# Another order for the first and last gathers of expert rows, a new split of the last sixteen sums, one pause less in a normalisation

### What is the reference?

```python
def one_block(xb):
    q = (xb @ w_query).reshape(PEER_BLOCK, PEER_HEADS, 2, D_SUBKEY)
    s = jnp.einsum('nhpd,pkd->nhpk', q, sub_keys).astype(jnp.float32)
    top_s, top_i = lax.top_k(s, TOPK)
    ...
    best_s, best_j = lax.top_k(cand_s, TOPK)
    experts = jnp.take_along_axis(cand_e, best_j, axis=-1)
    gates = jax.nn.softmax(best_s, axis=-1)
    act = jax.nn.gelu(jnp.einsum('nd,nhkd->nhk', xb, expert_down[experts]), approximate=False)
    coef = (gates * act.astype(jnp.float32)).astype(xb.dtype)
    return jnp.einsum('nhk,nhkd->nd', coef, expert_up[experts])
```

### Which lines change?

It does four things. The first six up rows are asked for between down rows 9 to 14, and no longer after down rows 16 to 21. In the last step the rows k = 0 to 7 take the up slots and k = 8 to 15 the down slots, asked for in the order 0, 8, 1, 9, and so on to 7, 15; before, the even k took up slots and the odd k down slots, asked for in the order of k. TensorE sums 8 of the last 16 rows and no longer 6. And one pause between the mean square and the root in the layer norm of the second and third tile group is gone.

```diff
--- before.py
+++ after.py
@@ -70,7 +70,7 @@
                       "weigh": TOPK * 8 - LEAD + 15}
 
 
-PE_SHARE = [0] * 6 + [8] * 2 + [6] * 13 + [12] * 3 + [TOPK] * 11 + [6]
+PE_SHARE = [0] * 6 + [8] * 2 + [6] * 13 + [12] * 3 + [TOPK] * 11 + [8]
 
 
 def by_pe(u):
@@ -115,14 +115,11 @@
 U_AT = places(lambda u: u % U_EARLY if u // TOPK < LATE else u % U_LATE)
 
 
-IN_DOWN, LAST_UP = {}, U_AT[EVENTS - TOPK:]
-for _j in range(TOPK // 2):
-    _even, _down = EVENTS - TOPK + 2 * _j, EVENTS - TOPK // 2 + _j
-    U_AT[_even] = LAST_UP[_j]
-for _j in range(TOPK // 2):
-    _odd, _down = EVENTS - TOPK + 2 * _j + 1, EVENTS - TOPK // 2 + _j
-    U_AT[_odd] = (U_LATE + D_AT[_down][0], D_AT[_down][1] + 1, None)
-    IN_DOWN[_odd] = _down
+IN_DOWN = EVENTS - TOPK // 2
+for _u in range(IN_DOWN, EVENTS):
+    U_AT[_u] = (U_LATE + D_AT[_u][0], D_AT[_u][1] + 1, _u)
+
+FIRST_UP = 9
 
 
 
@@ -851,8 +848,8 @@
                 slot, use, before = U_AT[u]
                 if before is None and slot // 2 < MORE:
                     consumed(pool, max(n for n in range(len(CHUNKS)) if CHUNK_AT[n][0] == NW + slot // 2))
-                if u in IN_DOWN:
-                    pool.wait_ge(s_dotted, IN_DOWN[u] + 1)
+                if u >= IN_DOWN:
+                    pool.wait_ge(s_dotted, before + 1)
                 elif before is not None:
                     if by_pe(before):
                         pool.wait_ge(s_psum, PE_BEFORE[before] + 1)
@@ -865,10 +862,16 @@
 
             for u in range(LEAD):
                 down_row(u)
-            for u in range(EVENTS):
+                if 0 <= u - FIRST_UP < U_EARLY:
+                    up_row(u - FIRST_UP)
+            for u in range(EVENTS - TOPK):
                 if u + LEAD < EVENTS:
                     down_row(u + LEAD)
+                if u >= U_EARLY:
+                    up_row(u)
+            for u in range(EVENTS - TOPK, IN_DOWN):
                 up_row(u)
+                up_row(u + TOPK // 2)
 
 
         @block.tensor
@@ -1753,8 +1756,6 @@
                     dve.drain()
                     mean_square(x, 4, s_lnv)
                     yield "part"
-                    if g:
-                        yield "part"
                     r = reciprocal_root(s_lns, before + c + 1, 4)
                     nc.vector.scalar_tensor_tensor(out=x, in0=x, scalar=r, in1=table(g, "gv", ""), op0=ALU.mult, op1=ALU.mult)
                     yield "part"
```

### What did one profiled run look like?

The page is one execution under the profiler, slowest core; times in us unless marked ns, Lnnn a source line. Parts: engine busy times, 40 slices in busy tenths (PEclk is TensorE's granted clock), DMA queues, the critical chain, the costliest instruction groups (busy, mean ns, idle before and its releaser), DMA issues.

```text
span 2245.3 us, 24689 instructions
## 1 busy us (share of the span) xinstructions
PE 1784.9 (79%) x7798; PEld 1220.0 (54%) x7798; DVE 1549.2 (69%) x3441; ACT 548.2 (24%) x1178; POOL 1291.1 (58%) x1197
## 2 busy tenths in 40 slices
PE   4989889888996958968789868874886677687785
PEld 2779778767884736745577336753553222232231
DVE  1221486898788677678787667778688886776655
ACT  1140123764111221146220311201222321221120
POOL 0020176666556645667756556656667677767773
PEclk8999989999998978989886778997998899899998
DMA  9998789998999999999999999999999999999997
GB/s 347 416 316 327 279 338 414 411 330 320 372 403 363 397 381 364 393 395 344 377 407 407 353 392 396 412 399 352 412 389 376 351 396 409 393 409 408 409 409 283
DMA packets 216770, 844.75 MB, mean 376 GB/s; under 512 B 26560, under 2 KB 32888, under 8 KB 195137
## 3 DMA queue, kind: packets, MB, share of 16 engines
q0 software_dynamic: 167168, 605.66, 69.8%
q1 hardware_dynamic: 35044, 215.27, 24.5%
q10 hardware_dynamic: 14428, 22.24, 2.8%
HBM read 826.01 MB, written 16.80 MB: 375 GB/s over the span
## 4 chain that ended last, share of the span: by engine, by line
PE 35%; DMA 22%; DVE 15%; POOL 12%; issue 7%; DVEq 4%; ACT 3%; ACTq 1%; SPq 0%; POOLq 0%
PE bank L906 13%; DMA gather_ring<-in_expert_down,expert_numbers 13%; PE bank L897 9%; DMA gather_ring<-in_expert_up,expert_numbers 6%; POOL gather_ring L861 5%; PE bank L1253 5%; POOL gather_ring L842 5%; DVE gather_ring L1995 4%; DVE expert_sums L2026 2%; PE bank L1120 2%; DMA v_tokens<-in_expert_up,expert_numbers 2%; DVE score_scratch L1899 1%; DVEq L2008 1%; ACTq L1305 1%; DMA finish_row<-x_tiles 1%
## 5 line engine op out<-in xcount | busy, mean ns | idle before, releaser
L842 POOL DMA_INDIRECT gather_ring<-in_expert_down,expert_numbers x510 | 590.2, 1157 | 493.3 <-DVE expert_dots L1995 251.2
L1253 PE MATMUL bank<-gather_ring,coef_diagonals 128*128 128x512 f32 x1080 | 589.1, 686 | 294.9 <-DMA gather_ring<-in_expert_up,expert_numbers 188.8
L861 POOL DMA_INDIRECT gather_ring<-in_expert_up,expert_numbers x531 | 575.1, 1083 | 255.3 <-issue 141.0
L1995 DVE CUSTOM_DVE_ANT_0 gather_ring<-gather_ring,h_tiles 128x1024 f32<-128x1024 f32 x410 | 500.6, 1225 | 219.5 <-DMA gather_ring<-in_expert_down,expert_numbers 200.0
L1253 PEld LDWEIGHTS bank<-gather_ring,coef_diagonals 128*128 128x128 f32 x1080 | 217.4, 216 | 600.5 <-issue 470.9
L906 PE MATMUL bank<-hT,weight_chunks 128*128 128x256 f32 (+2 forms) x1952 | 361.8, 346 | 20.4 <-ACT hT L1331 8.7
L906 PEld LDWEIGHTS bank<-hT,weight_chunks 128*128 128x128 f32 x1952 | 332.4, 198 | 61.7 <-issue 40.9
L2026 DVE SCALAR_TENSOR_TENSOR expert_sums<-gather_ring,expert_coefs,expert_sums 128x1024 f32<-128x1024 f32 x257 | 330.4, 1286 | 16.0 <-DMA gather_ring<-in_expert_up,expert_numbers 8.2
L897 PE MATMUL bank<-weight_chunks,hT 128*128 128x256 f32 x896 | 203.6, 386 | 7.2 <-ACT qT L1338 7.2
L897 PEld LDWEIGHTS bank<-weight_chunks,hT 128*128 128x128 f32 x896 | 173.0, 195 | 39.2 <-issue 16.2
L1576 ACT ACTIVATE coef_diagonals<-identity,expert_coefs 128x128 f32<-128x128 f32 x312 | 109.7, 395 | 296.2 <-DVE expert_coefs L2006 136.1
(11 more groups left out here) (283 smaller groups left out, 2147.6 us busy)
## 6 DMA issues: line engine op xcount, KB each, us to landing
weight_chunks<-in_w_in SPq DMA_DIRECT2D x74, 1024.0 KB
weight_chunks<-in_w_query SPq DMA_DIRECT2D x19, 1024.0 KB
gather_ring<-in_w_ada SPq DMA_DIRECT2D x14, 1024.0 KB
weight_chunks<-in_w_out SPq DMA_DIRECT2D x11, 1024.0 KB
weight_chunks<-in_w_ada SPq DMA_DIRECT2D x10, 1024.0 KB
gather_ring<-in_w_in SPq DMA_DIRECT2D x10, 1024.0 KB
weight_chunks<-in_w_branch_a SPq DMA_DIRECT2D x9, 1024.0 KB
weight_chunks<-in_w_branch_b SPq DMA_DIRECT2D x9, 1024.0 KB
```

The lines of the kernel that those rows point to most:

```text
L842: pool.indirect_dma_start(out=d_row(slot), out_offset=None, in_=down, in_offset=bass.IndirectOffsetOnAxis(ap=expert[:, t, h * TOPK + k:h * ...
L861: pool.indirect_dma_start(out=u_row(slot), out_offset=None, in_=up, in_offset=bass.IndirectOffsetOnAxis(ap=expert[:, t, h * TOPK + k:h * T ...
L1253: mm = nc.tensor.matmul(bank[6 + half], diag[:, n % 8, :], u_row(slot)[:, half * 512:(half + 1) * 512], start=(u == PE_TILE[t][0]), stop=( ...
L1995: nc.vector.tensor_tensor_reduce(out=row, in0=row, in1=x, scale=1.0, scalar=0.0, op0=ALU.mult, op1=ALU.add, accum_out=dots[:, m % 2, k:k + ...
```

### What were the times without the change?

| | us |
|---|---|
| median of 3 runs | 2242.29 |
| lowest, highest | 2240.47, 2247.15 |
| the profiled execution | 2247.15 |
| its span in the profile | 2245.3 |
| busy: TensorE matmul / VectorE / GpSimd / ScalarE | 1784.9 / 1549.2 / 1291.1 / 548.2 |
| mean busy share of the 16 DMA engines | 9 tenths or more in nearly all of 40 slices |
| moved by DMA | 844.75 MB, mean 376 GB/s |

### Faster or slower?

Slower: a run takes 0.64% more time than it did.

The changed kernel took 2262.68 us (median of 10 runs, 2257.1 to 2275.98), the kernel before 2250.82 us on the same chip in the same rounds (median of 10). The ratio is 1.0064, with a 95% interval from 1.004 to 1.0088: slower by 9 to 20 us. The forecast was 2245.8 us with a range up to 2255, 0.16% above the 2242.3 us then known of before; the kernel came out 0.64% slower. The kernel before itself stands 8.5 us higher here than in its first three executions, 2250.8 against 2242.3 us. Ratios and their intervals are those on record, taken over the rounds; the quotient of two medians differs from them by up to 0.17% (here 1.0053).

What follows compares the result with a forecast made beforehand. The prediction took the kernel as bound by its DMA traffic over most of the span. From 2242.3 us, less 3.5 us at the start, plus 7 us at the end, it forecast 2245.8 us, range 2236 to 2255.

Steps and rivals of the forecast that it cites:

- The start: First step's gathers: six early up rows fill 4.7 us of idle transfer time, less later GELU and projections; 3.5 us gained.
- Bound by its DMA traffic: Over most of the span: DMA share 1.00 in a long middle stretch, bytes unchanged by the change; only start and end open.
- The end: Last step: row 7 lands fifteenth, TensorE then sums five rows on end; product 5.8 us later, 7 us lost with low clock.
- The pause: Layer norm: the pause taken out sits in events that have slack; given nothing.
- The strongest other side: Start and end: early rows gain all 7.7 us, end burst costs only 3 us, giving 2237.6 us or less; faster given 0.17.

### Why was the prediction wrong?

**The main cause.** The change costs 0.6% in two places. At the start, six gathers of up rows, for which nobody waits yet, are put between the last gathers of down rows of the first step, for which VectorE, ScalarE and TensorE wait in turn: GpSimd asks for the last of these 6.0 us later, the first GELU of the expert part starts 8.7 us later, and that of the sixteenth step is still 9.2 us late. At the end, rows 0 to 7 of the last step land in turns with rows 8 to 15, but each of the two summing engines takes its rows in the order of their number, so TensorE, which has the odd ones, waits for row 7, which lands next to last, with 9, 11, 13 and 15 still to do: 42.7 us pass from the last GELU to the end and not 36.0. With the early gathers behind those down rows the first GELU was back on time and the kernel 0.30% slower than before, not 0.64%; with the last rows summed in the order of their landing the end took 36.0 us again and the kernel was 0.17% slower than before (intervals of some 0.25% either way).

**The start had the wrong sign: this step failed.** The prediction took the kernel for bound by its transfers, counted 4.7 us of idle transfer time there and forecast 3.5 us gained. It named the opposing path (the last dot of the first step already waits for its row) and gave it only "part" of the gain. So the delay of that dot is the term that was mis-sized: it was taken as a part of the 4.7 us and was 8.7 us, and no gain showed against it. GpSimd asks for that row 6.0 us later, since six requests of 1.2 us and more go ahead of it (part of them in time in which it had waited for dots), and its wait was 2.7 us longer in this execution. In four kernels with the six requests ahead, the request came 6 to 7 us later, the wait was 9.2 to 12.2 us and the first GELU 6.7 to 11.2 us late; in four without, the wait was 9.4 to 9.8 us. So the late request is shown, and that the data of the up rows lengthens the wait is not. Behind that dot the chain is serial: dot, GELU, ScalarE's eviction of the projection, and then, from 308.21 to 382.84 us in the kernel before, TensorE on the chain of waits without a gap. The profile before showed it: the chain passed through the DMA of that row, 9.52 us, and through the GELU at 307.59 us straight into TensorE at 308.21. What the extra gathers moved early, 0.9 MB, was lost again 15 us later, when TensorE and the dots stood late and 2.2 MB less was moved.

**"Bound by its DMA traffic" was too coarse.** The gain was forecast from it: with a share of 1.00 in a long stretch, bytes moved into an idle place should have been a gain and a delay should have been made good. Neither showed: a delay of 9 us before the first step stood at 9 us still at the sixteenth, 900 us later. And the kernel that asks for the six rows early without delaying the dot was no faster than the one that does not ask for them early (0.30% and 0.25% slower than before). The trace of before held the warning. This is its chain of waits from 330 to 800 us, by line:

```profile
by line: PE bank L906 29.6%; PE bank L897 22.7%; DMA gather_ring<-in_expert_down,expert_numbers 9.1%; POOL gather_ring L861 4.1%; issue 3.7%; POOL gather_ring L842 3.5%; PE bank L1028 3.0%; PE bank L1029 2.6%; PE bank L1030 2.5%; ACT L1392 
```

TensorE's projections (lines 906 and 897) are over half of it and the waits for down rows 9.1%, in a stretch with a DMA share near 1 (0.97 from 400 to 800 us). Nor is a share near 1 always the same rate: it went with 357 to 399 GB/s in the stretches from 1205 to 1345 us and with 414 GB/s from 315 to 330 us. A high mean share says that the transfers are busy, not that everything before them may slip. From 800 to 1205 us, where waits for down rows are 19.7% of the chain and GpSimd's requests 18.8%, nothing was made good either, and no run shows why.

**The end was right in mechanism and size.** The prediction said that row 7 of the last step would land fifteenth of sixteen, that five rows would then be summed on end by TensorE, that the product with the gate would start 5.8 us later, and with a low clock perhaps 3 us more; it counted 7 us. The product started 6.6 us later against the last GELU (33.5 and 26.9 us) and the end came 6.7 us later. That the size came out so close is partly luck, as two errors cancel: rows on end came at 1.8 us each and not 1.96 (eight matmuls in 3.60 us), and the granted clock was 0.65 where they began, which made two of them 4.79 us. Where the burst ran at the full clock, in the changed kernel with the start alone put back, the product started 4.9 us later than before.

**The pause was right.** It was given nothing; with it alone taken out, the kernel measured 0.9993 of before (0.9975 to 1.0011), which leaves room for 2.5 us of loss at most.

**The base.** Of the 16.9 us between the forecast and the measured 2262.7 us, 8.5 are none of these steps: the kernel before, taken as 2242.3 us from three executions, has a median of 2250.8 us over ten. The rest, 8.4 us by the medians and 11 by the ratio, is about what the start makes, 3.5 us of gain forecast and 9 us of loss in its place.

**The strongest other side** was named as faster, with all 7.7 us of the early rows gained. It should have been on the slow side: the same six requests ahead of the row that the chain waits for, some 9 us lost at the start and 7 at the end, which is about what came.

**What stays open.** How the loss divides by the times alone: some 0.35% or 0.20% for the start and 0.4% to 0.5% or 0.25% to 0.30% for the end, depending on whether one part is taken out of the changed kernel or stands alone in the kernel before. The traces say 9 us (0.4%) up to the sixteenth step and 6.7 us (0.3%). How much of the 9 us is left at the last GELU they cannot say, as single executions scatter by some 10 us on the way.

### What carries over to other kernels?

Before requests are moved ahead, find the request that the chain of waits runs through at that place and see how many of the moved ones go ahead of it: each costs its time on the issuing engine (here six of them cost 6 to 7 us), and idle transfer time in a window says nothing of that. Where two engines consume what lands in order, hand out the work by the order of landing; a split of slots that changes the order of the requests must change the order of consumption with it. And a late start is not made good by a kernel merely because some resource has a high mean share in its long middle.

### What did the runs show of the hardware?

The last gather of the first step, 128 rows of 4 KB, took 9.4 to 9.8 us from its request to its dot with the requests of down rows alone ahead of it in four kernels, and 9.2 to 12.2 us with up rows between them in four others. GpSimd's requests stood 1.24 us apart at the closest (0.94 us of work and 0.30 us between). After 7 us of idling TensorE's four matmuls on 512 columns took 3.75 us for one row at a granted clock of 0.50, and 1.95 to 1.96 us where it idled for 0.5 us between rows. The last rows land one by one behind the end of nearly all the traffic. In the changed kernel row 7 was waited for until 2243.95 us, and in the kernel before the last row until 2233.53 us; the windows just before that (us; busy us of TensorE, of its weight loads, of VectorE, ScalarE and GpSimd; granted clock, DMA share, GB/s):

```profile
2240.00:2244.00 4.00, 0.95 (x4) 0.15 (x2) 2.55 (x2) 0.00 (x0) 0.00 (x0) 1.00 0.07 27
```

```profile
2228.00:2233.00 5.00, 3.20 (x7) 0.87 (x5) 3.39 (x3) 0.00 (x0) 0.00 (x0) 1.00 0.06 25
```

A share of 0.06 to 0.07 of 16 engines is about one engine, and 25 to 27 GB/s is about a sixteenth of the 408 and 409 GB/s a few us earlier in the two. By these figures one engine, behind the others, was still moving its part of each row; a sixteenth of a row of 0.52 MB at 25.6 GB/s takes 1.3 us by this estimate, which is about the distance between the last rows. Which engine it was, and why it was behind, the views do not show. I had not expected the scatter in the middle: between the GELUs of steps 15 and 17 single executions took 129.1 us (the kernel with the start put back) and 146.9 us (the kernel with the pause alone taken out), at granted clocks of 0.76 and 0.70 in the stretch from 1205 to 1345 us, though the two kernels differ in the last step alone.
